# Down projections: high weight parts rounded by transfers on GpSimd's queue instead of ScalarE copies

**Profile.** The page is one execution under the profiler, slowest core; times in us unless marked ns, Lnnn a source line. Parts: engine busy times, 40 slices in busy tenths (PEclk is TensorE's granted clock), DMA queues, the critical chain, the costliest instruction groups (busy, mean ns, idle before and its releaser), DMA issues.

```text
span 2030.9 us, 40762 instructions
## 1 busy us (share of the span) xinstructions
PE 2015.1 (99%) x15326; PEld 1962.2 (97%) x15326; DVE 1669.0 (82%) x2459; ACT 973.4 (48%) x1772; POOL 356.0 (18%) x218
## 2 busy tenths in 40 slices
PE   9999999999999999999999999999999999999998
PEld 8999999999879999999999999999987899999998
DVE  7999998755667999998689999976467599999975
ACT  6544453354646444453364444434546464444533
POOL 1222200032111222200012222001321213222000
PEclk9999999999999999999999999999999999999999
DMA  4323232342122232322223322324221123232331
GB/s 135 104 83 103 84 93 85 88 111 67 35 55 84 84 103 83 103 86 86 79 85 103 103 83 82 113 79 114 74 69 45 50 76 104 85 101 80 95 98 66
DMA packets 235894, 175.39 MB, mean 86 GB/s; under 512 B 35200, under 2 KB 232064, under 8 KB 235776
## 3 DMA queue, kind: packets, MB, share of 16 engines
q1 hardware_dynamic: 233664, 171.68, 28.4%
q10 hardware_dynamic: 2112, 2.10, 0.3%
HBM read 170.14 MB, written 3.62 MB: 86 GB/s over the span
## 4 chain that ended last, share of the span: by engine, by line
PE 92%; DVE 4%; ACT 2%; issue 1%; DMA 0%; DVEq 0%; SPq 0%
PE pair L1515 43%; PE pair L1464 32%; PE pair L1687 9%; PE pair L1837 1%; PE pair L1557 1%; DVE t_parts L2187 1%; PE pair L1817 1%; PE pair L1828 1%; PE pair L1823 1%; PE pair L1860 1%; PE pair L1845 1%; PE pair L1655 1%; ACT square L943 1%; DVE t_parts L2470 0%; DMA x_tok<-in_x_sample_dram 0%
## 5 line engine op out<-in xcount | busy, mean ns | idle before, releaser
L1515 PE MATMUL pair<-t_parts,chunk_high 128*128 128x288 f32 x4480 | 893.7, 295 | 2.3 <-issue 1.7
L1515 PEld LDWEIGHTS pair<-t_parts,chunk_high 128*128 128x128 f32 x4480 | 718.7, 188 | 3.8 <-DVE chunk_low L2152 3.8
L1515 PE MATMUL pair<-t_parts,chunk_low 128*128 128x288 f32 x2240 | 661.1, 295 | 0.0
L1515 PEld LDWEIGHTS pair<-t_parts,chunk_low 128*128 128x128 f32 x2240 | 420.9, 188 | 0.0
L988 ACT ACTIVATE chunk_high<-chunk_sum 128x512 fp32r<-128x512 f32 x320 | 199.4, 631 | 380.2 <-DVE chunk_sum L2140 184.7
L885 POOL TENSOR_TENSOR chunk_low<-set_raw,chunk_high 128x512 fp32r<-128x512 f32 x160 | 229.9, 1446 | 719.0 <-ACT chunk_high L988 719.0
L879 POOL TENSOR_TENSOR w_low<-raw,w_high 128x1024 fp32r<-128x1024 f32 (+1 forms) x46 | 113.0, 2459 | 590.4 <-ACT w_high L936 590.4
L2152 DVE TENSOR_TENSOR chunk_low<-chunk_sum,chunk_high 128x512 fp32r<-128x512 f32 x320 | 207.1, 689 | 8.1 <-ACT chunk_high L988 0.5
L1464 PE MATMUL pair<-hidden_high,w_high 128*128 128x288 f32 x868 | 186.1, 296 | 0.0
L1464 PE MATMUL pair<-hidden_high,w_low 128*128 128x288 f32 x868 | 185.9, 296 | 0.0
L1464 PE MATMUL pair<-hidden_low,w_high 128*128 128x288 f32 x868 | 185.6, 295 | 0.0
(11 more groups left out here) (312 smaller groups left out, 3833.5 us busy)
## 6 DMA issues: line engine op xcount, KB each, us to landing
set_raw<-in_w_gate_dram SPq DMA_DIRECT2D x44, 1024.0 KB, 5.3
set_raw<-in_w_up_dram SPq DMA_DIRECT2D x43, 1024.0 KB, 5.3
raw<-in_w_down_dram SPq DMA_DIRECT2D x64, 448.0 KB, 3.6
down_raw<-in_w_down_dram SPq DMA_DIRECT2D x16, 1024.0 KB, 5.1
raw<-in_w_in_dram SPq DMA_DIRECT2D x20, 512.0 KB, 3.9
raw<-in_w_in_dram SPq DMA_DIRECT2D x16, 256.0 KB, 3.9
raw<-in_w_out_dram SPq DMA_DIRECT2D x8, 512.0 KB, 3.4
raw<-in_w_out_dram SPq DMA_DIRECT2D x16, 256.0 KB, 3.9
```

The source lines that it names most:

```text
L1515: mm = nc.tensor.matmul(out, c[:, j, p, :], tr[p // 2][:, seat(p), x, t, :], start=p == 0 and n == 0, stop=p == KP - 1 and n == 2)
```

**Old kernel.**

| | before |
|---|---|
| time, median of 3 runs | 2032.18 us (2031.95 to 2032.79) |
| span of the profiled execution | 2030.9 us |
| mean granted TensorE clock, share of full speed | 0.999 |
| TensorE matmul busy | 2015.1 us (99%) |
| VectorE busy | 1669.0 us (82%) |
| ScalarE busy | 973.4 us (48%) |
| GpSimd busy | 356.0 us (18%) |
| moved by transfers | 175.39 MB, mean 86 GB/s |

**Reference program.**

```python
def ffn_half(x, g, wg, wu, wd):
    h = rmsnorm(x, g)
    return x + 0.5 * ((jax.nn.silu(h @ wg) * (h @ wu)) @ wd)

def layer(h, pos, cache, n1, w1g, w1u, w1d, nm, w_in, ...,
          w_out, n2, w2g, w2u, w2d):
    h = ffn_half(h, n1, w1g, w1u, w1d)
    z = rmsnorm(h, nm) @ w_in
    m, st = token_mix(z, pos, ...)
    h = h + m @ w_out
    h = ffn_half(h, n2, w2g, w2u, w2d)
    return h, st
```

**Patch.** GpSimd gets a new function `down_highs`. For each of the 16 plain slots of a down stage it issues one transfer from the weights in DRAM straight into `wh`, whose type is fp32r, so that the transfer rounds; each moves 128 x 7 rows of 512 B. It waits for the release of the slot four before, for the low part two slots before, and for the same product of TensorE (A12, S2, ...) at which ScalarE's copy stood. ScalarE's `high` keeps its waits for these slots and its place, and only counts. VectorE's `low_for_pool` waits for the raw transfer and for the rounding transfer in place of ScalarE's count. The raw transfers on SyncE's queue stay.

```diff
--- before.py
+++ after.py
@@ -589,6 +589,7 @@
         y_left, y_right = sem("y_left"), sem("y_right")
         last_half, last_h = sem("last_tile_half"), sem("last_h_half")
         down_in = sem("down_in")
+        cast_in = [sem(f"down_slot_high_in{r}") for r in range(2)]
         d_high, d_sum, d_used = sem("down_chunk_high"), sem("down_chunk_sum"), sem("down_chunk_used")
         d_low = sem("down_chunk_low")
         d_left, d_out, d_scaled, h_part = sem("down_left"), sem("down_out"), sem("down_scaled"), sem("h_part")
@@ -905,12 +906,32 @@
                     src = set_raw[b][:, :, :, n * P:(n + 1) * P].rearrange("p q e c -> p e q c")
                     nc.gpsimd.tensor_tensor(out=cl[:, js], in0=src, in1=ch[:, js].bitcast(F32), op=ALU.subtract).then_inc(low_by_pool, 1)
 
+            def down_highs(layer, w, d):
+                weights = a[("w1_down", "w2_down")[w]][layer]
+                for n in range(DOWN_SLOTS):
+                    k0, m, s = down_first(n), down_tile_of(n), d + n
+                    slot_done(pool, layer, s - RING)
+                    pool.wait_ge(low_ready, layer * SLOTS + (RAW + max(s - 1, d)))
+                    if n < 3:
+                        pool.wait_ge(chunk_used, 7 * set_number(layer, w, MP - 1, 1) + (2, 4, 6)[n])
+                    elif n == 3:
+                        pool.wait_ge(chunk_used, 7 * set_number(layer, w, MP - 1, 1) + 7)
+                    for g in range(4):
+                        if n in (2 * g + 6, 2 * g + 7):
+                            pool.wait_ge(d_used, 7 * down_set(2 * layer + w, g) + (A12 if n == 2 * g + 6 else S2) + 1)
+                    if n in (14, 15):
+                        pool.wait_ge(d_used, 7 * down_set(2 * layer + w, 3) + (S4 if n == 14 else A22) + 1)
+                    pool.sem_inc(waits_passed, 1)
+                    src = weights[k0 * P:(k0 + DOWN_K) * P, m * P:(m + 1) * P].rearrange("(k p) n -> p k n", p=P)
+                    nc.gpsimd.dma_start(wh[s % RING][:, 0:DOWN_K * P].rearrange("p (k c) -> p k c", c=P), src).then_inc(cast_in[n % 2], 16)
+
             def ffn(layer, w, d):
                 for b in range(2):
                     plain_lows(layer, w, b)
                 with pool.Fori(1, MP) as i:
                     for b in range(2):
                         chunk_lows(set_number(layer, w, i, b), b)
+                down_highs(layer, w, d)
                 pool.wait_ge(low_ready, layer * SLOTS + (d + RAW + DOWN_SLOTS))
 
             for layer in range(DEPTH):
@@ -928,6 +949,9 @@
                 act.wait_ge(raw_loaded[s % RAW], raw_goal(layer, s, ahead))
                 act.wait_ge(slot_used, layer * SLOTS + ahead + (s + 1))
                 n = slot_size(s % SLOTS)
+                if raw_from(s):
+                    act.sem_inc(high_ready, 1)
+                    return
                 if s == KEY_SLOT:
                     nc.scalar.activation(key_columns(wh[s % RING])[0], raw_keys(s), ACT.Copy).then_inc(key_high, 1)
                     nc.scalar.activation(wh[s % RING][:, 2 * KD * C_ROPE:2 * KD * C_ROPE + KQ * P], raw[s % RAW][:, KD * C_ROPE:KD * C_ROPE + KQ * P],
@@ -2339,8 +2363,10 @@
 
             def low_for_pool(layer, s):
 
-                dve.wait_ge(high_ready, layer * SLOTS + (s + 1))
                 n = slot_size(s)
+                at, ph = (s - F1D, 2 * layer) if s < ZIN else (s - F2D, 2 * layer + 1)
+                dve.wait_ge(raw_loaded[s % RAW], raw_goal(layer, s, 0))
+                dve.wait_ge(cast_in[at % 2], 16 * (ph * KD + at // 2 + 1))
                 nc.vector.tensor_tensor(wl[s % RING][:, 0:n], raw[s % RAW][:, raw_from(s):raw_from(s) + n], wh[s % RING][:, 0:n].bitcast(F32), ALU.subtract).then_inc(low_ready, 1)
 
             def down(layer, w, base_slot, tail):
```

**Forecast.** The prediction took TensorE, busy 99% of the span, as the bound. It summed 2032 + 10 (16 block sets losing 0.6 us each) - 0 (ScalarE's copies removed) = 2042 us, between 2031 and 2075 us.

**Outcome.** Slower: a run takes 1.6% more time than it did.

| | before | after |
|---|---|---|
| time, median | 2032.07 us (2031.91 to 2032.79, 4 runs) | 2065.55 us (2064.71 to 2067.04, 4 runs) |
| span of the profiled execution | 2030.9 us | 2062.6 us |
| TensorE matmul busy | 2015.1 us | 2025.7 us |
| ScalarE busy | 973.4 us | 916.4 us |
| GpSimd busy | 356.0 us | 413.7 us |

The kernel became slower: the ratio is 1.0164, with a 95% interval from 1.0151 to 1.0176, so 33.5 us were lost.

The account below looks back on a forecast made before the run.

Parts of the forecast that it names:

- main mechanism: Block sets: a late high part delays in-order VectorE and the sums TensorE needs before the plain slots; about 10 us lost.
- Direction: Whole kernel: slower, forecast 2042 us from 2032 us; chances 0.66 slower, 0.30 same, 0.04 faster.
- The limit of 4.6 us: Block sets: a transfer of up to 4.6 us from issue is hidden; each microsecond above it stalls TensorE.
- The delay of 5.2 us as a mean: Block sets' rounding transfers: 5.2 us mean, within an expected 4.5 to 6 us, so each set loses 0.6 us.
- The openings at 1 us at most: Openings of the down stages: worth a further 1 us at most.
- the forecast's dearer case: Block sets: if GpSimd descriptor work makes the transfer 7 us, 16 sets lose 2.4 us each, giving 2070 us.
- The rival of traffic: Follow-up theory, not in the prediction: added transfers slow everything by contention; 2058 us or more whatever VectorE's order; no chance given.

**Why the prediction was wrong in size, and right in its main mechanism.**

**Direction and main mechanism: right.** The forecast was 2042 us, 10 us slower than before, and the kernel took 2065.55 us, 33.5 us slower. It said that ScalarE's copies lie off the path and that removing them gains nothing, while a high part that lands late holds up VectorE, which works in order, and with it the sums that TensorE needs before the plain slots behind a block set. This is the main cause of the loss. In the changed kernel TensorE waits 17.0 us for those sums in 15 places, and never did before. When ScalarE's copies in the kernel before were made late by about as much as the transfers of sets g=1 and g=2, with no transfer added, that kernel lost 20.5 us (2052.78 against 2032.29). When VectorE took the sums ahead of the late slot, with all transfers kept, the time came down by 15.3 us, from 2065.55 to 2050.28.

**The limit of 4.6 us: right.** The forecast said that a high part may come up to 4.6 us after the moment at which ScalarE's copy started before, and that TensorE stalls for what is beyond. With ScalarE's copies made late, a low part that starts 5.8 us after that moment leaves a wait of 1.2 us, so 4.6 us is hidden.

**The delay of 5.2 us as a mean: too small.** This is the term that failed for the block sets. The forecast let the transfer start when ScalarE's copy did, and had 5.2 us from there to the landed high part, the time of the issue included. But in block set g=1 of the first down stage GpSimd's issue began 2.12 us after ScalarE's copy of the first product's sum (334.19 - 332.07), where before ScalarE's own copy of the slot began 1.47 us after it (331.38 - 329.91). This is the row of before with the copy of that sum:

```profile
329.91 0.41 ACT L1124 ACTIVATE down_sums<-pair 128x288 f32<-128x288 f32 x1 [1.05 <-PE pair L1687]
```

So 0.65 us passes before the transfer is even issued. From the issue to VectorE's low part it then took 4.28 us as a mean in the last sets (g=3) of the four down stages, 5.37 in g=2 and 6.33 in g=1, and 5.08 over the first slots of all 16 sets. Together that is 5.7 us in place of 5.2: the transfer itself took about what was forecast, and the later issue came on top. Beyond the limit of 4.6 us it is 1.1 us a set in place of 0.6. For 16 sets that is 18 us, against 17.0 us of waits in the trace and 10 us in the forecast.

**Why sets g=1 and g=2 are slowest.** There the transfer runs beside the 1 MB raw load of the next block set. With that load held until the transfer had landed, the first slots of these sets took 4.06 to 4.68 us from issue to low part in place of 4.91 to 7.31. The load then met the transfer of the set's second slot (up to 7.80 us from issue to low part), VectorE stood there in its place, and the kernel still took 2062.95 us. The Trainium skill's page DMA: Bandwidth & Descriptors, section Issuing engines are not separate DMA queues, says that transfers from several engines run on the same 16 DMA engines and interleave; these two measurements agree. The same page of the Trainium skill, section Anatomy of one DMA, fits a transfer from GpSimd as 2.0 us plus its bytes divided by 436,000 per us, which for 448 KB would be an estimate of 3.1 us. The trace shows 3.9 us at the least and 4.5 as the median, so here the measurement decides.

**The openings at 1 us at most: wrong.** The forecast put the openings of the four down stages, the plain slots 0 to 5 ahead of the block sets, at 1 us at most and gave no reason. With these slots back on ScalarE's copies the kernel took 2059.30 us in place of 2065.55, so the openings cost 6.2 us. Before, VectorE had no slack there, 21.79 us of work in 22.00 us (VectorE is the third pair behind the comma):

```profile
271.90:293.90 22.00, 22.00 (x167) 21.98 (x166) 21.79 (x27) 17.17 (x21) 0.00 (x0) 1.00 0.38 112
```

The first low part, shown here before and after the change, began 1.3 us later because VectorE waited for its transfer (269.34 against 268.02), and so did the next three, to 285.99 against 284.67:

```profile
268.02 1.09 DVE L2344 TENSOR_TENSOR w_low<-raw,w_high 128x896 fp32r<-128x896 f32 x1
```

```profile
269.34 1.09 DVE L2370 TENSOR_TENSOR w_low<-raw,w_high 128x896 fp32r<-128x896 f32 x1 [1.27 <-DMA w_high<-in_w_down_dram]
```

VectorE, without slack, made up nothing of this, and TensorE waited for the hidden values' low parts (3.9 us) and the slots' low parts (5.2 us).

**What was not in the forecast at all.** A stall can cost more than itself. The down stages of the changed kernel have two stalls of over 2 us, and behind each the granted clock fell to half for about 3.5 us, about 1.4 us each time. It is no rule that these runs settle: with the slots ahead of the block sets back on ScalarE's copies, three of four stalls of 2.7 to 3.0 us had such a fall behind them and one of 2.8 us had none. Waits for the sums (17.0), waits in the openings (9.1), two waits of 1.1 us together in block sets and the two clock falls (about 3) make about 30 of the 31.7 us by which the profiled span grew; the rest is not assigned. That the forecast's dearer case, a transfer of 7 us and a time of 2070 us, lies near the measured time is luck: it has the sets lose 38 us, where TensorE waited 17.0 us for the sums.

**The rival of traffic.** The 29 MB more do not cost much by loading the transfer engines in general, since 15.3 us came back, with all of them still moving, when VectorE took the sums ahead of the late slot. As far as these runs show, they cost where the one transfer that VectorE stands in front of is stretched. Issuing the rounding transfers earlier was not tried: the slot's buffer holds the block set's chunks until the product that they now wait for.

**What to carry to other kernels.**

Before a copy on an idle engine is replaced by a transfer, compare the delay from the releasing event to the data, not the engine's busy time: here 1 us became 5 to 8, and an in-order engine behind it carried the delay to sums that had nothing to do with the slot. Look in that engine's order for what stands behind the wait and when its consumer needs it, and check in each stretch how much slack the engine has, as a full one passes every microsecond on. Where buffers tie the issue to an event shortly before the use, as here, look first whether the transfer's whole delay fits between the two.

**What the runs showed of the hardware that I had not expected.**

- GpSimd began to issue a transfer about 0.65 us later after the same progress of TensorE than ScalarE began a copy, and each issue then kept it busy for 0.93 us.
- A rounding transfer of 448 KB took 3.9 us at the least, 4.5 as the median and 7.9 at the most from issue to landing; beside it, raw transfers of that size went from 3.6 to 4.1 us.
- A TensorE stall of 2.3 us was followed by 4 us with mean granted clocks of 0.60 and 0.55, while 16 waits of 1.2 us in another run, and one of 2.8 us in a third, left the clock at full speed.
